# FFN weight tiles kept in HBM as bf16 in the first half of each FFN and read back by SyncE's queue in the second

## The chip, the cores and the metric

The kernel runs on the 8 cores of one Trainium2 chip, one sequence of the batch on each core, with no traffic between the cores. The metric is the device time of the slowest core, in microseconds (us); less is better.

## The reference, cut to what matters

One decoder layer in three parts: a SwiGLU FFN, a mixer (an RG-LRU group beside an HGRN2 group), and a second SwiGLU FFN, each with a norm before and after it and with a shift, scale and gate for each sequence (adaLN).

```python
def swiglu(h, w_gate, w_up, w_down):
    return (jax.nn.silu(h @ w_gate) * (h @ w_up)) @ w_down

mod = (jax.nn.silu(c) @ w_ada + b_ada).reshape(c.shape[0], N_MOD, 1, D_MODEL)
sh1, sc1, g1, shm, scm, gm, sh2, sc2, g2 = [mod[:, i] for i in range(N_MOD)]
h = modulate(rms_norm(x, ln_ffn1_pre), sh1, sc1)
x = x + 0.5 * g1 * rms_norm(swiglu(h, ffn1_w_gate, ffn1_w_up, ffn1_w_down), ln_ffn1_post)
...   # the mixer
h = modulate(rms_norm(x, ln_ffn2_pre), sh2, sc2)
x = x + 0.5 * g2 * rms_norm(swiglu(h, ffn2_w_gate, ffn2_w_up, ffn2_w_down), ln_ffn2_post)
```

The model width is 1024, the FFN width 2816. A core has a prompt of 2048 tokens (`T`) and 16 single-token samples (`NS`). All inputs and outputs are float32 in HBM; the matmuls take bf16 operands.

## The kernel before

`ffn` is called twice, the first time with `fi` 0 and the second with `fi` 1 and `last=True`; the mixer runs between them, and a barrier of all engines and DMAs stands after each part. The residual `xT` (features on partitions, tokens on the free axis) stays in SBUF throughout.

An FFN takes its 2048 tokens in two halves (`half` 0 and 1) of two blocks (`bi`) of 512 tokens. SBUF does not hold the weights, so each half loads all of them. In a half, 11 steps `jg` each use a tile of `w_gate` and one of `w_up` (1024 x 256, `wg` and `wu`, two buffers each). A step has two columns of 128 (`jj`) by two blocks, and each of these four is 8 matmuls for gate and 8 for up, 512 columns wide, then a Silu on ScalarE and a product on VectorE. Then 8 steps `dc` each use a tile of `w_down` (2816 x 128, `wd`, two buffers): 22 matmuls for each block. The first half also takes the 16 samples along, with small matmuls beside each step. After the down steps come the post norm and the residual add of the first block, the pre norm of the next half's two blocks, the post norm and add of the second block, and in the first half the samples' own post norm. In the second FFN each block's result is sent out from SyncE's queue as soon as it is done (line 498), and the samples' after them (line 513).

Weights are loaded by `kb.dma(pool, "w", ...)`: DMAs issued by GpSimd, which read float32 and write bf16 to SBUF. `load_gu(jg + 1)` stands at the start of step `jg`, `load_d(dc + 1)` at the start of step `dc`; a load waits until the matmuls that used its buffer before are done. In the first FFN GpSimd's queue also loads the adaLN weights `w_ada` in 72 pieces into a ring of three tiles `wada`: 16 pieces ahead of the FFN, then one after each of the (column, block) pairs (`mod_piece`, line 446), the last 12 of them in the second half. TensorE runs a piece's 8 small matmuls in order between the others.

Every engine works through its instructions in program order. `KB._deps` derives the waits from what each instruction reads (`R`) and writes (`W`), by tile or by slot of a tile (`Sl`), and the waits are put ahead of the instruction on its engine. Before the change SyncE issues nothing in the first FFN behind the inputs, and in the second only the outputs.

Of the kernel before, what the change touches and what calls it, by code (L numbers as in the profile page):

```python
# [7 lines left out]
BF16 = mybir.dt.bfloat16  # L8
# [8 lines left out]
NJ = DFF // 128  # L17
# [44 lines left out]
class KB:  # L62
# [95 lines left out]
            tok = (eng, eng.count + 1)  # L158
        self._register(tok, R, W)

    NCH = {"in": 8, "w": 8, "out": 8}

    def dma(self, qeng, chan, out, in_, R=(), W=()):
        if self.dry:
# [2 lines left out]
        self.rr[chan] = i + 1  # L167
        ch = self.chan(f"{chan}{i % self.NCH[chan]}")
        R = self._keys(R)
# [63 lines left out]
def build(stage=STAGE):  # L233
    nc = bass.Bass("TRN2", target_bir_lowering=False)
    es = contextlib.ExitStack()
    with es:
        _build(nc, es, stage)
    return nc


def _build(nc, es, stage):
    def DI(name, shape):
        return nc.dram_tensor(name, shape, F32, kind="ExternalInput").ap()

    def DO(name, shape):
        return nc.dram_tensor(name, shape, F32, kind="ExternalOutput").ap()
# [14 lines left out]
    h0T_d = DI("h0T", [512, NS])  # L261
    conv0T_d = DI("conv0T", [512, 3, NS])
    S0_d = DI("S0", [NS, 4, 128, 128])

    yT_d = DO("yT", [D, T])
    ysT_d = DO("ysT", [D, NS])
# [7 lines left out]
    kb = KB(nc, es)  # L274
    pe, act, dve, pool, sp = kb.pe, kb.act, kb.dve, kb.pool, kb.sp

    def SB(name, shape, dt=F32, stack=es):
        return stack.enter_context(nc.sbuf_tensor(name, shape, dt))
# [21 lines left out]
    for blk in range(4):  # L300
        kb.dma(sp, "in", xT[:, :, blk * 512:(blk + 1) * 512], xT_dv[:, :, blk * 512:(blk + 1) * 512],
               W=[Sl(xT, blk)])
# [55 lines left out]
    def ffn(l, fi, last):  # L358
        A, G, sh = Acoef[l], Gcoef[l], shift(l)
        with contextlib.ExitStack() as fs:  # L360
# [3 lines left out]
            wg = [SB(f"wg{fi}_{i}", [128, 8, 256], BF16, fs) for i in range(2)]  # L364
            wu = [SB(f"wu{fi}_{i}", [128, 8, 256], BF16, fs) for i in range(2)]
            wd = [SB(f"wd{fi}_{i}", [128, NJ, 128], BF16, fs) for i in range(2)]
# [18 lines left out]
            wg_v = wg_d[fi].rearrange("(c p) n -> p c n", p=128)  # L385
            wu_v = wu_d[fi].rearrange("(c p) n -> p c n", p=128)
            wd_v = wd_d[fi].rearrange("(j p) n -> p j n", p=128)
# [27 lines left out]
            for half in range(2):  # L415
# [4 lines left out]
                    for bi, blk in enumerate(blks):  # L420
                        prenorm(blk, bi)
                def load_gu(jg_):
                    kb.dma(pool, "w", wg[jg_ % 2][:], wg_v[:, :, jg_ * 256:(jg_ + 1) * 256], W=[wg[jg_ % 2]])
                    kb.dma(pool, "w", wu[jg_ % 2][:], wu_v[:, :, jg_ * 256:(jg_ + 1) * 256], W=[wu[jg_ % 2]])

                load_gu(0)
                for jg in range(NJ // 2):
                    wgb, wub = wg[jg % 2], wu[jg % 2]
                    if jg + 1 < NJ // 2:
                        load_gu(jg + 1)  # L430
                    for jj in range(2):
                        j = 2 * jg + jj
                        js = slice(jj * 128, (jj + 1) * 128)
                        for bi in range(2):
                            n = cnt["n"]
                            cnt["n"] += 1
                            pg, pu = pb[n % 2], pb[2 + n % 2]
                            for kcx in range(8):
                                kb.mm(pg[:], wgb[:, kcx, js], Sl(hT[bi].ap[:, kcx, :], bi), kcx == 0, kcx == 7)
                            for kcx in range(8):  # L440
                                kb.mm(pu[:], wub[:, kcx, js], Sl(hT[bi].ap[:, kcx, :], bi), kcx == 0, kcx == 7)
                            s = sg[n % 2]
                            kb.A(s[:], pg[:], AF.Silu)
                            kb.tt(Sl(actT[bi][:, j, :], j), s[:], pu[:], ALU.mult)
                            if fi == 0:
                                mod_piece([pb[5], pb[6], pb[7]])
                        if half == 0:
                            o = 64 + 32 * (j % 2)
                            psg = Sl(pb[4][:, o:o + NS], ("sg", j % 2))
                            psu = Sl(pb[4][:, o + NS:o + 2 * NS], ("su", j % 2))  # L450
                            for kcx in range(8):
                                kb.mm(psg, wgb[:, kcx, js], hsT[:, kcx, :], kcx == 0, kcx == 7)
                            for kcx in range(8):
                                kb.mm(psu, wub[:, kcx, js], hsT[:, kcx, :], kcx == 0, kcx == 7)
                            kb.A(sgs[:], psg, AF.Silu)
                            kb.tt(Sl(actsT[:, j, :], j), sgs[:], psu, ALU.mult)
                pend = []
                def load_d(dc_):
                    kb.dma(pool, "w", wd[dc_ % 2][:], wd_v[:, :, dc_ * 128:(dc_ + 1) * 128], W=[wd[dc_ % 2]])

                load_d(0)
                for dc in range(8):
                    wdb = wd[dc % 2]
                    if dc + 1 < 8:
                        load_d(dc + 1)
                    for bi in range(2):
                        m = cnt["m"]
                        cnt["m"] += 1
                        py = pb[5 + m % 2]
                        for j in range(NJ):  # L470
                            kb.mm(py[:], wdb[:, j, :], Sl(actT[bi][:, j, :], j), j == 0, j == NJ - 1)
                        while pend:
                            pend.pop(0)()
                        kb.A(Sl(yv[bi].ap[:, dc, :], *yv[bi].slots), py[:], AF.Copy)
                        s = sq[cnt["q"] % 4]
                        cnt["q"] += 1
                        kb.A(s[:], py[:], AF.Square)
                        pend.append(lambda s=s, bi=bi, dc=dc: kb.mm(pb[4][:, :] if bi == 0 else pb[7][:, :], ones_d[:],
                                                                   s[:], start=(dc == 0), stop=(dc == 7), inc=True))
                    if half == 0:  # L480
                        psy = Sl(pb[3][:, dc * NS:(dc + 1) * NS], ("ys", dc))
                        for j in range(NJ):
                            kb.mm(psy, wdb[:, j, :], Sl(actsT[:, j, :], j), j == 0, j == NJ - 1)
# [593 lines left out]
```

How the kernel before makes its waits and increments, by code:

```python
    def _wait(self, eng, need):  # L125
        for src, cnt in need.items():
            if eng.seen.get(src, 0) >= cnt:
                continue
            eng.h.wait_ge(src.sem, cnt * (16 if isinstance(src, _Chan) else 1))
            eng.seen[src] = cnt
# [15 lines left out]
    def op(self, eng, fn, R=(), W=(), inc=True):  # L146
        if self.dry:
            return
        R = self._keys(R)
        W = self._keys(W)
        self._wait(eng, self._deps(eng, R, W))
        ins = fn(eng.h)
        if inc:
            ins.then_inc(eng.sem, 1)
            eng.count += 1
            tok = (eng, eng.count)
        else:
            tok = (eng, eng.count + 1)
        self._register(tok, R, W)
# [64 lines left out]
    def finish(self):  # L224
        for ch in self.chans.values():
            if self.sp.seen.get(ch, 0) < ch.count:
                self.sp.h.wait_ge(ch.sem, ch.count * 16)
        for e in (self.pe, self.act, self.dve, self.pool):
            if e.count:
                self.sp.h.wait_ge(e.sem, e.count)
# [738 lines left out]
def barrier(kb):  # L969
    engs = [kb.pe, kb.act, kb.dve, kb.pool, kb.sp]
    for e in engs:
        for o in engs:
            if o is not e and o.count and e.seen.get(o, 0) < o.count:
                e.h.wait_ge(o.sem, o.count)
                e.seen[o] = o.count
        for ch in kb.chans.values():
            if ch.count and e.seen.get(ch, 0) < ch.count:
                e.h.wait_ge(ch.sem, ch.count * 16)
                e.seen[ch] = ch.count
    kb.res.clear()
```

## Time and profile before

| | |
|---|---|
| median of 3 runs | 2237.68 us (2231.44 to 2239.61) |
| the profiled execution: span of its slowest core (core 6) | 2245.6 us |
| spans of the eight cores in it | 2213.1 to 2245.6 us |
| busy in that span: TensorE matmuls | 1430.6 us, 64% |
| VectorE, ScalarE, GpSimd | 744.5, 661.5, 324.9 us |
| the DMAs that GpSimd issues (software queue) | 423712 packets, 130.31 MB, 56.2% of 16 engines' span |
| the DMAs that SyncE issues (hardware queue) | 30832 packets, 26.61 MB, 4.3% |

The profile is one execution on the slowest of the cores. The span runs from the core's first to its last instruction; no other time of that execution is known, so its own time is the span, 7.9 us above the median of the runs. Bytes are those written, so a weight tile counts with its bf16 size and is read with twice that. Busy time of TensorE is modelled from pipelined matmuls.

### The profile page before, as it was taken

What the parts mean: (1) busy time and instruction counts of PE and PEld (TensorE: products, weight loads), DVE (VectorE), ACT (ScalarE), POOL (GpSimd) and SP (SyncE); (2) the same over time, 40 slices, a digit from 0 to 9 for tenths busy, and PEclk for the clock granted to TensorE, in tenths of its full rate; (3) what the DMA queues carried; (4) which work ended last, traced back from release to release, by engine and by line L of the source; (5) the groups of instructions that cost most, each with busy time, mean ns of one, the idle gap of its engine ahead of it and who ended that gap; (6) DMA issues with size and microseconds to landing.
All of it is one profiled execution on the core that took longest, in us unless ns stands there. A gap on an engine that the chain in (4) does not pass through costs nothing.

```text
span 2245.6 us, 24311 instructions; the slowest of 8 cores (2213.1 to 2245.6 us)
## 1 busy us (share of the span) xinstructions
PE 1430.6 (64%) x8150; PEld 669.5 (30%) x8289; DVE 744.5 (33%) x1270; ACT 661.5 (29%) x1066; POOL 324.9 (14%) x358
## 2 busy tenths in 40 slices
PE   0178889469995022554463454555439999479993
PEld 0034444134442001231131122123114444134441
DVE  0122210332103152662566377176342210432203
ACT  0221111411122003444454354344451111511121
POOL 0222221021100311121120112111001111001110
PEclk9989999689998555776775777677669999689997
DMA  7969996467852956862552356353234557446763
GB/s 178 109 62 122 130 89 66 54 63 84 92 52 27 156 51 111 78 61 24 56 50 26 34 52 61 33 56 38 26 45 57 76 64 68 85 77 75 83 65 88
DMA packets 454663, 158.46 MB, mean 71 GB/s; under 512 B 338704, under 2 KB 446224, under 8 KB 454544
## 3 DMA queue, kind: packets, MB, share of 16 engines
q0 software_dynamic: 423712, 130.31, 56.2%
q1 hardware_dynamic: 30832, 26.61, 4.3%
q8 instruction: 69, 1.13, 0.2%
q14 instruction: 50, 0.41, 0.1%
HBM read 274.13 MB, written 13.05 MB: 128 GB/s over the span
## 4 chain that ended last, share of the span: by engine, by line
PE 53%; DMA 13%; DVE 13%; issue 9%; ACT 9%; SPq 1%; POOL 1%; DVEq 0%; ACTq 0%; POOLq 0%
PE pb L181 52%; DMA wada<-w_ada 7%; DVE tmp L209 3%; DVE xT_sb L197 3%; DMA w_ring<-w_in 3%; DMA wo<-w_out 2%; DVE mtmp L209 2%; SPq L175 1%; DMA wd<-w_down 1%; ACT hy L192 1%; DVE TL L209 1%; ACT T L192 1%; ACT L192 1%; PE pb L185 1%; DVE Zs L213 1%
## 5 line engine op out<-in xcount | busy, mean ns | idle before, releaser
L181 PE MATMUL pb<-hy,wg 128*128 128x512 bf16 x1361 | 336.2, 388 | 14.3 <-ACT hy L192 11.4
L181 PE MATMUL pb<-hy,wu 128*128 128x512 bf16 x1382 | 333.9, 382 | 1.6 <-issue 0.2
L181 PE MATMUL pb<-actT,wd 128*128 128x512 bf16 x1378 | 312.8, 382 | 13.0 <-DMA wd<-w_down 11.5
L197 DVE TENSOR_TENSOR actT<-sg,pb 128x512 bf16<-128x512 f32 x176 | 121.0, 688 | 502.9 <-PE pb L181 486.0
L192 ACT ACTIVATE sg<-pb 128x512 f32<-128x512 f32 x176 | 105.1, 597 | 469.4 <-PE pb L181 452.2
L181 PE MATMUL pb<-mhT,w_ring 128*128 128x512 bf16 x752 | 186.8, 410 | 59.5 <-ACT mhT L192 56.8
L181 PEld LDWEIGHTS pb<-hy,wu 128*128 128x128 bf16 x1408 | 139.1, 99 | 170.8 <-issue 8.3
L181 PEld LDWEIGHTS pb<-actT,wd 128*128 128x128 bf16 x1408 | 137.4, 98 | 175.7 <-issue 15.5
L181 PEld LDWEIGHTS pb<-hy,wg 128*128 128x128 bf16 x1408 | 133.8, 99 | 165.9 <-issue 23.3
L175 POOL DMA_DIRECT2D w_ring<-w_in x120 | 105.6, 882 | 445.0 <-PE pb L181 383.8
L209 DVE SCALAR_TENSOR_TENSOR tmp<-hy,Gcoef,rstd 128x512 f32<-128x512 f32 x64 | 47.7, 746 | 356.3 <-ACT rstd L192 356.3
L192 ACT ACT_TABLE_LOAD x50 | 64.2, 1283 | 248.4 <-PE pb L181 62.7
L181 PEld LDWEIGHTS pb<-mhT,w_ring 128*128 128x128 bf16 x768 | 79.0, 105 | 161.7 <-issue 87.5
L192 ACT ACTIVATE hy<-pb 128x512 f32<-128x512 f32 x64 | 38.2, 597 | 274.6 <-PE pb L181 268.8
L175 POOL DMA_DIRECT2D wada<-w_ada x72 | 63.5, 882 | 305.3 <-PE pb L181 304.4
L175 POOL DMA_DIRECT2D wg<-w_gate x44 | 38.6, 878 | 445.5 <-PE pb L181 411.8
L181 PE MATMUL pb<-sq,ones_d 128*128 128x512 bf16 x125 | 56.8, 483 | 65.5 <-ACT sq L192 65.5
L181 PE MATMUL pb<-siluT,wada 128*128 128x17 bf16 x576 | 25.2, 172 | 110.3 <-DMA wada<-w_ada 57.2
L181 PE MATMUL pb<-mixT,wo 128*128 128x512 bf16 x248 | 79.4, 470 | 24.1 <-DVE mixT L197 18.8
L175 POOL DMA_DIRECT2D wo<-w_out x40 | 35.0, 878 | 355.5 <-PE pb L181 355.4
L175 POOL DMA_DIRECT2D wd<-w_down x32 | 43.0, 1347 | 300.2 <-PE pb L181 300.2
L181 PE MATMUL pb<-qT,Sbf 128*128 128x64 bf16 x128 | 30.1, 235 | 87.2 <-ACT Sbf L192 87.2
(198 smaller groups left out, 1502.6 us busy)
## 6 DMA issues: line engine op xcount, KB each, us to landing
w_ring<-w_in POOLq DMA_DIRECT2D x120, 256.0 KB, 6.3
wg<-w_gate POOLq DMA_DIRECT2D x44, 512.0 KB, 7.5
wu<-w_up POOLq DMA_DIRECT2D x44, 512.0 KB, 8.8
wd<-w_down POOLq DMA_DIRECT2D x32, 704.0 KB, 8.4
wada<-w_ada POOLq DMA_DIRECT2D x72, 256.0 KB, 7.7
wo<-w_out POOLq DMA_DIRECT2D x40, 256.0 KB, 4.6
xT_sb<-xT SPq DMA_DIRECT2D x4, 2048.0 KB, 30.2
yT<-xT_sb SPq DMA_DIRECT2D x4, 2048.0 KB, 6.9
```

What stands on the lines that cost most here:

```text
L175: qeng.h.dma_start(out=_ap(out), in_=_ap(in_)).then_inc(ch.sem, 16)
L181: self.op(self.pe, lambda e: e.matmul(_ap(out), _ap(lhsT), _ap(rhs), start=start, stop=stop), R=[lhsT, rhs], W=[out], inc=inc)
L185: self.op(self.pe, lambda e: e.transpose(_ap(out), _ap(in_), _ap(ident)), R=[in_, ident], W=[out], inc=inc)
L192: self.op(self.act, lambda e: e.activation(out=_ap(out), in_=_ap(in_), func=func, **kw), R=[in_, bias, scale], W=[out])
L197: self.op(eng, lambda e: e.tensor_tensor(_ap(out), _ap(in0), _ap(in1), op), R=[in0, in1], W=[out])
L209: self.op(eng, lambda e: e.scalar_tensor_tensor(_ap(out), _ap(in0), _ap(sc), _ap(in1), op0, op1), R=[in0, sc, in1], W=[out])
L213: self.op(self.dve, lambda e: e.tensor_tensor_scan(_ap(out), _ap(d0), _ap(d1), _ap(init), op0, op1), R=[d0, d1, init], W=[out])
```

## The change

In the first half a weight tile is loaded as before, and as soon as it has landed SyncE issues a DMA that copies it, as bf16, into a tensor in HBM, one contiguous block for each tile. In the second half SyncE issues the load of that block into the same SBUF buffer (channel `ws`), and GpSimd issues no load of FFN weights. The order of the matmuls and the buffers are as they were.

```diff
-    NCH = {"in": 8, "w": 8, "out": 8}
+    NCH = {"in": 8, "w": 8, "out": 8, "ws": 8}
...
+    wg_s = [nc.dram_tensor(f"wg_keep{i}", [NJ // 2, 128, 8, 256], BF16, kind="Internal").ap() for i in range(2)]
+    wu_s = [nc.dram_tensor(f"wu_keep{i}", [NJ // 2, 128, 8, 256], BF16, kind="Internal").ap() for i in range(2)]
+    wd_s = [nc.dram_tensor(f"wd_keep{i}", [8, 128, NJ, 128], BF16, kind="Internal").ap() for i in range(2)]
...
                 def load_gu(jg_):
-                    kb.dma(pool, "w", wg[jg_ % 2][:], wg_v[:, :, jg_ * 256:(jg_ + 1) * 256], W=[wg[jg_ % 2]])
-                    kb.dma(pool, "w", wu[jg_ % 2][:], wu_v[:, :, jg_ * 256:(jg_ + 1) * 256], W=[wu[jg_ % 2]])
+                    for w_, v_, k_ in ((wg, wg_v, wg_s[fi]), (wu, wu_v, wu_s[fi])):
+                        b_ = w_[jg_ % 2]
+                        if half == 0:
+                            kb.dma(pool, "w", b_[:], v_[:, :, jg_ * 256:(jg_ + 1) * 256], W=[b_])
+                            kb.dma(sp, "out", k_[jg_], b_[:], R=[b_], W=[Sl(k_, jg_)])
+                        else:
+                            kb.dma(sp, "ws", b_[:], k_[jg_], R=[Sl(k_, jg_)], W=[b_])
...
                 def load_d(dc_):
-                    kb.dma(pool, "w", wd[dc_ % 2][:], wd_v[:, :, dc_ * 128:(dc_ + 1) * 128], W=[wd[dc_ % 2]])
+                    b_ = wd[dc_ % 2]
+                    if half == 0:
+                        kb.dma(pool, "w", b_[:], wd_v[:, :, dc_ * 128:(dc_ + 1) * 128], W=[b_])
+                        kb.dma(sp, "out", wd_s[fi][dc_], b_[:], R=[b_], W=[Sl(wd_s[fi], dc_)])
+                    else:
+                        kb.dma(sp, "ws", b_[:], wd_s[fi][dc_], R=[Sl(wd_s[fi], dc_)], W=[b_])
```

## Rows read from the trace of the kernel before

**Rows 1.** The page's head line.

```profile
span 2245.6 us, 24311 instructions; the slowest of 8 cores (2213.1 to 2245.6 us)
```

**Rows 2.** Busy time by stage: first FFN's first gate/up, second FFN's last down.

```profile
core 6: us, PE busy (x) PEld busy (x) DVE busy (x) ACT busy (x) POOL busy (x), PEclk, DMA share, GB/s
...
128.00:314.00 186.00, 165.64 (x1323) 82.89 (x1344) 40.07 (x108) 28.81 (x63) 52.63 (x61) 0.97 1.04 109
...
2130.00:2212.00 82.00, 80.86 (x370) 36.63 (x375) 0.69 (x1) 17.71 (x33) 8.05 (x6) 1.00 0.55 53
```

**Rows 3.** TensorE's waits (us, times, longest): 128 to 314; 464 to 706; 1683 to 1926.

```profile
PE pb L181 <- DMA wada<-w_ada: 18.6, 8, 6.4
...
PE pb L181 <- DMA wada<-w_ada: 3.6, 2, 2.5
...
PE pb L181 <- DMA wd<-w_down: 1.1, 2, 0.7
```

**Rows 4.** Chain that ended last, first FFN's first half: start, length, what.

```profile
185.19 9.32 DMA wada<-w_ada
...
194.65 4.22 PE pb L181 x40
...
201.13 10.53 DMA wada<-w_ada
```

**Rows 5.** TensorE's timeline at three waits: start, length, instructions, idle before.

```profile
177.11 0.37 PE L181 MATMUL pb<-siluT,wada 128*128 128x17 bf16 x8 [3.48 <-DMA wada<-w_ada]
177.33 3.48 PE L181 MATMUL pb<-hy,wg 128*128 128x512 bf16 x8
...
229.64 0.35 PE L181 MATMUL pb<-siluT,wada 128*128 128x17 bf16 x8 [2.25 <-DMA wada<-w_ada]
229.84 1.89 PE L181 MATMUL pb<-hy,wg 128*128 128x512 bf16 x8
...
401.64 6.38 PE L181 MATMUL pb<-actT,wd 128*128 128x512 bf16 x21 [2.85 <-DMA wd<-w_down]
```

**Rows 6.** Issue to landing, 180 to 300: wg, wu, wada, in this order.

```profile
DMA to landing us min/median/max: 6.5/7.6/8.0
...
DMA to landing us min/median/max: 8.7/9.7/10.7
...
DMA to landing us min/median/max: 4.8/8.3/11.2
```

**Rows 7.** The same chain, first FFN's down steps and second half.

```profile
346.43 10.41 PE pb L181 x67
...
389.01 12.27 DMA wd<-w_down
...
483.74 11.95 DMA wada<-w_ada
```

**Rows 8.** Issue to landing of wd, first halves: 336 to 385, 1862 to 1900.

```profile
DMA to landing us min/median/max: 7.3/7.5/7.7
...
DMA to landing us min/median/max: 7.9/9.1/10.4
```

**Rows 9.** Timeline of all engines where the second FFN's halves meet.

```profile
1941.02 35.60 SPq L175 DMA_DIRECT2D yT<-xT_sb  x2
...
1976.90 0.36 PE L181 MATMUL pb<-sqs,ones_d 128*128 128x16 bf16 x8 [23.40 <-DVE sqs L197]
1977.12 3.57 PE L181 MATMUL pb<-hy,wg 128*128 128x512 bf16 x8
...
1979.26 0.37 SPq L175 DMA_DIRECT2D ysT<-xsT_sb  x1
```

**Rows 10.** Issue to landing of the outputs: yT (four DMAs), then ysT.

```profile
DMA to landing us min/median/max: 6.8/6.9/8.9
...
DMA to landing us min/median/max: 6.5/6.5/6.5
```

**Rows 11.** Busy time by stage: inside one store of yT, nothing else moving.

```profile
1942.00:1948.00 6.00, 0.00 (x0) 0.00 (x0) 4.77 (x7) 4.86 (x8) 0.00 (x0) 0.50 0.93 347
```

## The prediction

> **What bounds the kernel now.** I read the page's head first, for the time against which the sum is made [rows 1]; then the busy time by stage, to see which stage has TensorE as its limit; then what TensorE waits for in each stage, and the chain of waits there; last the landing times of the weight loads and the timeline of the place where the two halves of the second FFN meet.
>
> The second halves, which the change relieves, have nothing to give. In the last down steps TensorE is busy 80.86 of 82 us at a granted clock of 1.00, the 2.4 GHz level, and its 370 matmuls come to 80.86 / 370 = 0.219 us each [rows 2]. In the second half of the first FFN TensorE waits for data 3.6 us in all, twice, for pieces of `w_ada` and never for an FFN weight [rows 3]. The casting loads there are long but hidden.
>
> The first half of the first FFN is the tight place. TensorE is busy 165.64 of 186 us and the 16 DMA engines are busy throughout (share 1.04; it passes 1 because durations of packets overlap) [rows 2]. TensorE waits 18.6 us there, 8 times, always for `wada` [rows 3]. The chain says why: at the start of a step GpSimd issues `wg`, `wu` and a `wada` piece, in this order; that piece lands 9.32 to 10.53 us later, 4.22 us of matmuls follow, and 201.13 - 194.65 - 4.22 = 2.3 us of issues come before the next piece goes out [rows 4]. So a delay of that piece passes straight into the step's length.
>
> **The change part by part.** Every term is against the profiled execution, 2245.6 us [rows 1], which is 7.9 us over the median of the runs, 2237.7; I move the difference over to the median.
>
> *Price of a write back.* No row of before shows a store of 4 KB per partition. The nearest is the store of `yT`: 347 GB/s at a share of 0.93, or 373 GB/s with all engines busy [rows 11]. A `wg` or `wu` tile of 524 KB then costs 1.4 us of all 16 engines, a `wd` tile of 721 KB 1.9 us.
>
> *Write back in the first FFN's gate/up steps.* The tiles are loaded as before, and each step adds two writes, 2.8 us of engine time, where the engines are already full. What counts is what gets ahead of the `wada` piece. `wg` lands 7.6 us after its issue, `wu` 9.7 and the piece 8.3 in the median, up to 11.2 for the first of a step [rows 6]; they are issued 0.9 us apart, so on a scale that begins with `wg`'s issue they land at about 7.6, 10.6 and 11 to 13. The write of `wg` can start some 3 us before the piece lands, that of `wu` hardly. Low end: no delay, because a share over 1 leaves room for overlap. High end: both writes ahead of the piece, 2.8 us. I take one, 1.4 us, in 9 steps (the 8 waits, and the one step where the piece lands just in time): 9 x 1.4 = 12.6 us. Longer waits also cost clock. After a wait of 3.48 us the next 8 matmuls took 3.48 us instead of 1.89; after 2.25 us they took 1.89 [rows 5]; after 2.85 us 21 took 6.38 instead of 21 x 0.219 = 4.6. So TensorE came back at the 1.2 GHz level after the two longer waits and not after the shortest. With 1.4 us more on top, I reckon that 4 of the 6 waits that are short now (8 in 18.6 us, of which 6.4 and 3.5 are the long ones) lose 1.6 us each: 6.4 us; the ends are 0 and 6 x 1.6 = 9.6. Together **+19 us**, from 0 to 9 x 2.8 + 9.6 = 35.
>
> The rule that speaks against the change here is in the Trainium skill, "DMA: Bandwidth & Descriptors", section "Issuing engines are not separate DMA queues": DMAs of SyncE and GpSimd run on the same 16 engines and interleave, so another queue saves only issue time. The share of 1.04 agrees that the engines are full. By the rule, taken strictly, both writes would be paid in full, and this term would be its high end; that is rival 2 below.
>
> *Write back in the other first-half steps.* In the second FFN's gate/up there is no `wada`, and TensorE waits for no `wg` or `wu` [rows 3]; 2.8 us more per step are hidden behind matmuls. In the down steps a `wd` load lands 7.3 to 7.7 us after issue in the first FFN and 7.9 to 10.4 in the second [rows 8], in a step of 10.41 us [rows 7]. The write starts after landing, about when the next load is issued and GpSimd is still making its descriptors, so they overlap little. In the first FFN 2.7 us or more are to spare, in the second at worst none, and 1.1 us are lost there already [rows 3]. I take **+1 us**; ends 0 and 10 (five loads delayed by a whole write). Should the cover go, `wd` becomes the wait of every step.
>
> *Waits removed in the second half.* GpSimd's queue keeps only `wada` there. Now it issues the second half's first four tiles right behind the last `wd`, which then lands after 12.27 us instead of 7.5 [rows 7, 8], TensorE waits 2.85 us and runs 6.38 - 4.6 = 1.8 us slow [rows 5]. After the change SyncE issues those loads, behind the write of that `wd` tile, so not before it has landed: **-4.5 us** (ends -4.6 and 0). The two waits for `wada` behind `wg` and `wu` (one landed after 11.95 us [rows 7]) go too: **-3.6 us** [rows 3] (ends -3.6 and -2). All other loads of the second halves were hidden and stay so. What GpSimd no longer issues frees an engine on which nothing waits.
>
> *SyncE's order at the middle of the second FFN.* Before, `wg` and `wu` for the second half had been loaded by GpSimd long ahead, and TensorE went from the samples' sums at 1976.90 straight into `wg` at 1977.12 [rows 9]. After the change these loads stand on SyncE behind the two stores of `yT` and the store of `ysT` in program order. The second `yT` goes out last among those at about 1976.2 (the two issues end at 1941.02 + 35.60 = 1976.62), `ysT` at 1979.26 [rows 9], so the first `wg` load is issued at 1979.7 at the earliest. A store of `yT`, 2.1 MB, needs 5.6 us at 373 GB/s and lands after 6.9 [rows 10], so 1.3 us of a landing are not transfer. Low end: the load overtakes all and takes 1.4 + 1.3 us, landing at 1982.4: +5 us. High end: it starts when both stores have landed, 1976.2 + 8.9 = 1985.1 and 1979.26 + 6.5 = 1985.8 [rows 9, 10], and lands at 1988.5: +11. Most likely packets of one queue go in the order of issue, and the load's go as soon as the stores' last have gone, 1.3 us before 1985.8: it lands at 1984.5 + 1.4, about 1986, **+9 us**. Behind the waiting load on SyncE there is only `wu`, which follows 1.4 us later, less than TensorE's 3.57 us for the first 8 matmuls. The first FFN has no such stores, so its second half's first tiles are loaded before they are needed.
>
> The Trainium skill, same page, section "Queues, rings and completion order", has each engine take descriptors in ring order, which would put `wg` behind the stores; no row here shows a load behind a store on that queue. Its section "Anatomy of one DMA" gives, for GpSimd's DMAs, some 2 us plus bytes / 436 GB/s: 3.2 us for this tile, an estimate by which the term would be +6 if nothing stood ahead.
>
> *Sum:* 19 + 1 - 4.5 - 3.6 + 9 = **+21 us**, 2266.5 for the profiled execution and 2259 against the median.
>
> **Rivals.**
> 1. *Not slower: the first-half writes cost nothing.* Place: the `wada` piece of each step. For it: the engine share passes 1, and the write of `wg` may start too late to matter. Against it: the engines are busy all the time there. Sum without that term and the +1: 9 - 8.1 = +1, and -3 with the low end at the middle of the second FFN: 2235 to 2239. It decides where the delay is under 0.1 us a step.
> 2. *The writes are paid in full* (the shared engines above): 35 + 5 - 8 + 9 = +41, 2279. For it: share 1.04. Against it: `wu` lands too late for its write to hit the piece.
> 3. *The `wd` loads become the bound in the first halves' down steps*, 14 steps with 1.9 us less 0.5 of slack each: +20 on top, 2279. Against it: 7.5 us of 10.41 in the first FFN.
> 4. *Faster by more than 0.5%* would take a second-half stage that its loads hold back; the waits there show none beyond the 8 us counted.
>
> **How the numbers follow.** Some 0.5%, 11 us, is what a measurement of this kernel can tell from no change. My forecast has 0.58, rival 1 (with cases between it and the forecast, up to +11) 0.24, rival 2 0.10, rival 3 0.06, rival 4 0.02. The range is 2242 to 2284: its low end stands between rival 1 and the forecast, its high end just past rivals 2 and 3; outside lie most of rival 1 and the sum of all high ends. Faster 0.02; same 0.24; slower 0.74.
>
> **What the profile after would show.** Right: longer waits for `wada` from 128 to 330 us, about 35 us in all with the clock loss; no wait for `wada` or `wd` around the first FFN's middle; TensorE waiting for a `wg` DMA of SyncE some 9 us where the second FFN's halves meet; second halves as dense as before. It is wrong if the waits for `wada` stay near 18.6 us, if `wd` waits appear in each down step, or if the first `wg` of the second FFN's second half is there when the samples' sums are.

## The result and the profile after

The changed kernel takes 2270.12 us against 2237.68 us, 1.0151 times the time before (95% interval 1.0116 to 1.0186): 32 us slower, where 21 us were predicted. The range, 2242 to 2284 us, holds it. Times and ratios of all runs leave out executions in which the cores of one die or of both ran at a lower granted clock (0.73 to 0.81 in place of 0.82), which came with every sort of kernel, and the profiled execution of e12 is one of these, so its stages are not read.

The profiled execution after is that of core 6 again. Its own time is 2270.12 us. First the page's head line, its two DMA queues (packets, MB, share of 16 engines' span) and its traffic with HBM.

```profile
span 2268.6 us, 24620 instructions; the slowest of 8 cores (2241.5 to 2268.6 us)
...
q0 software_dynamic: 332640, 95.70, 42.7%
q1 hardware_dynamic: 48112, 95.82, 12.7%
...
HBM read 239.52 MB, written 47.65 MB: 127 GB/s over the span
```

The last line in the kernel before:

```profile
HBM read 274.13 MB, written 13.05 MB: 128 GB/s over the span
```

GpSimd's queue lost 34.6 MB, SyncE's gained 69.2 MB: half of that written in the first halves, half read in the second. With HBM the sum is what it was, 287.2 MB: a weight was read twice in float32, and is now read once in float32, written once and read once in bf16. So the change takes 34.6 MB out of the second halves and puts as many into the first ones. The span grew by 23.0 us over [rows 1].

To find the place I cut each core's trace at its own matmuls. A *stage* is the time from the first `wg` matmul of a half to its first `wd` matmul (gate/up), from there to the last `wd` matmul (down), and so on, as a mean over the eight cores; this takes out that the cores differ by some 30 us. After minus before, in us:

| part | before | after | difference | predicted |
|---|---|---|---|---|
| first FFN, first half, gate/up ("the tight stage" below) | 200.5 | 224.1 | **+23.7** | +19 |
| first FFN, first half, down | 87.0 | 85.4 | -1.6 | -4.5, +1 for the writes |
| first FFN, second half, gate/up and down | 239.9 | 235.4 | -4.7 | -3.6 |
| second FFN, first half, gate/up and down | 254.8 | 252.9 | -1.9 | 0 |
| second FFN, last `wd` matmul of the first half to first `wg` of the second ("the middle") | 52.0 | 62.1 | **+10.1** | +9 |
| second FFN, second half | 233.5 | 233.1 | -0.4 | 0 |

With 2.5 us in the rest (before the first gate matmul, the mixer, the end) this is the +27.7 us of a mean core.

TensorE's waits for data in five stretches of the kernel after (us, times, longest; `sqs` and `sq` belong to the norms): most of the tight stage (127 to 331), the first FFN's first down steps (343 to 440), that FFN's second half (475 to 706), the second FFN's first half (1694 to 1940) and its second half (1999 to 2233).

```profile
PE pb L181 <- DMA wada<-w_ada: 26.7, 9, 4.6
...
PE pb L181 <- DMA wd<-w_down: 11.1, 5, 7.8
...
PE pb L181 <- DVE sqs L197: 23.1, 1, 23.1
...
PE pb L181 <- ACT sq L192: 3.9, 1, 3.9
...
PE pb L181 <- DMA wg<-wg_keep: 10.8, 1, 10.8
```

The waits for `wada` went from 18.6 to 26.7 us [rows 3], the two in the second half are gone, and one new wait stands at the middle. The 7.8 us among the `wd` waits are those for the first tile of the down steps (7.6 before) and belong to the tight stage; the other four come to 3.3 us.

Busy time by stage after: the tight stage, the second FFN's second half, and the end of its down steps.

```profile
core 6: us, PE busy (x) PEld busy (x) DVE busy (x) ACT busy (x) POOL busy (x), PEclk, DMA share, GB/s
127.00:343.00 216.00, 180.10 (x1362) 87.67 (x1385) 41.95 (x113) 31.68 (x68) 55.20 (x62) 0.92 1.11 144
...
1999.00:2233.00 234.00, 232.89 (x1050) 105.24 (x1069) 30.23 (x44) 43.86 (x76) 0.00 (x0) 0.99 0.21 70
2150.00:2232.00 82.00, 81.63 (x374) 37.16 (x380) 1.37 (x2) 16.88 (x31) 0.00 (x0) 1.00 0.16 54
```

The last half is what the change was to relieve: GpSimd rests and the DMA share is 0.21, but TensorE is as dense as in [rows 2] and takes as long. Over the whole tight stage the granted clock of the mean core fell from 0.96 to 0.92.

The chain that ended last, in the tight stage after (start, length, what):

```profile
185.52 11.77 DMA wada<-w_ada
...
197.43 4.22 PE pb L181 x40
...
203.91 11.21 DMA wada<-w_ada
...
215.26 5.91 PE pb L181 x40
```

It is the loop of [rows 4] with a piece that takes 11.2 to 11.8 us where it took 9.3 to 10.5. Behind one of the two waits the 40 matmuls take 5.91 us and not 4.22. The timeline shows both, SyncE's writes between them, and then the middle of the second FFN (start, length, instructions, idle before):

```profile
197.43 0.35 PE L181 MATMUL pb<-siluT,wada 128*128 128x17 bf16 x8 [2.80 <-DMA wada<-w_ada]
197.63 1.89 PE L181 MATMUL pb<-hy,wg 128*128 128x512 bf16 x8
...
210.61 0.32 SPq L175 DMA_DIRECT2D wg_keep<-wg  x1
...
213.78 0.32 SPq L175 DMA_DIRECT2D wu_keep<-wu  x1
...
215.26 0.35 PE L181 MATMUL pb<-siluT,wada 128*128 128x17 bf16 x8 [2.24 <-DMA wada<-w_ada]
215.46 2.97 PE L181 MATMUL pb<-hy,wg 128*128 128x512 bf16 x8
...
1987.04 0.39 SPq L175 DMA_DIRECT2D yT<-xT_sb  x1
...
1987.65 0.36 PE L181 MATMUL pb<-sqs,ones_d 128*128 128x16 bf16 x8 [23.68 <-DVE sqs L197]
...
1990.06 0.37 SPq L175 DMA_DIRECT2D ysT<-xsT_sb  x1
...
1990.53 1.46 SPq L175 DMA_DIRECT2D wg<-wg_keep  x1
...
1998.86 3.57 PE L181 MATMUL pb<-hy,wg 128*128 128x512 bf16 x8 [10.84 <-DMA wg<-wg_keep]
```

At the middle the load of `wg` is issued 2.9 us behind the samples' sums and lands 8.2 us later; before, the tile was there [rows 9].

From issue to landing in the tight stage, 180 to 315: `w_gate`, `w_up`, `w_ada`, and the writes `wg_keep` and `wu_keep`; last the loads of `wg_keep` in the second FFN's second half, 2010 to 2150.

```profile
DMA to landing us min/median/max: 5.8/8.3/9.3
...
DMA to landing us min/median/max: 8.0/10.7/11.5
...
DMA to landing us min/median/max: 5.5/11.4/13.2
...
DMA to landing us min/median/max: 6.9/7.2/8.1
...
DMA to landing us min/median/max: 6.0/6.7/7.4
...
DMA to landing us min/median/max: 3.2/3.3/4.0
```

Not only the piece is later than in [rows 6]; `wg` and `wu` are too, by 0.7 and 1.0 us, though a write is issued only when the tile that it copies has landed. That did not fit the picture behind the prediction, and the experiments follow it.

### The profile page after: what moved, and what is told of

The parts are those of the page before. It is cut to its first block, busy times and chain, and to the rows that moved or that the text cites. A ratio compares the mean times of both kernels' runs of the same rounds, so it can differ in the third digit from the quotient of the medians.

```text
span 2268.6 us, 24620 instructions; the slowest of 8 cores (2241.5 to 2268.6 us)
## 1 busy us (share of the span) xinstructions
PE 1434.6 (63%) x8150; PEld 671.1 (30%) x8289; DVE 745.2 (33%) x1270; ACT 661.9 (29%) x1066; POOL 265.5 (12%) x298
## 4 chain that ended last, share of the span: by engine, by line
PE 52%; DMA 14%; DVE 13%; issue 9%; ACT 9%; SPq 2%; POOL 0%; DVEq 0%; ACTq 0%; POOLq 0%
PE pb L181 52%; DMA wada<-w_ada 6%; DMA w_ring<-w_in 4%; DVE tmp L209 3%; DVE xT_sb L197 3%; DMA wo<-w_out 2%; SPq L175 2%; DVE mtmp L209 2%; DMA wd<-w_down 1%; ACT hy L192 1%; DVE TL L209 1%; ACT L192 1%; ACT T L192 1%; DVE Zs L213 1%; ACT Sbf L192 1%
## 5 line engine op out<-in xcount | busy, mean ns | idle before, releaser
L181 PE MATMUL pb<-hy,wg 128*128 128x512 bf16 x1361 | 340.6, 392 | 25.0 <-ACT hy L192 11.2
L181 PE MATMUL pb<-actT,wd 128*128 128x512 bf16 x1378 | 310.7, 380 | 12.6 <-DMA wd<-w_down 11.1
L192 ACT ACT_TABLE_LOAD x50 | 64.2, 1283 | 262.0 <-DVE e L209 61.4
L181 PE MATMUL pb<-mixT,wo 128*128 128x512 bf16 x248 | 73.6, 443 | 23.1 <-DVE mixT L197 18.7
L192 ACT ACTIVATE T<-pb 128x512 f32<-128x512 f32 x64 | 37.7, 596 | 135.8 <-PE pb L181 135.7
L185 PE MATMUL pb<-ident_bf,khT 128*64 128x128 bf16 x128 | 15.1, 312 | 91.4 <-DVE khT L197 91.4
```

Of the source, the lines that this page charges most:

```text
L181: self.op(self.pe, lambda e: e.matmul(_ap(out), _ap(lhsT), _ap(rhs), start=start, stop=stop), R=[lhsT, rhs], W=[out], inc=inc)
L185: self.op(self.pe, lambda e: e.transpose(_ap(out), _ap(in_), _ap(ident)), R=[in_, ident], W=[out], inc=inc)
L192: self.op(self.act, lambda e: e.activation(out=_ap(out), in_=_ap(in_), func=func, **kw), R=[in_, bias, scale], W=[out])
```

## The experiments

All in one table; times are medians, and those of the kernel before beside them were 2235.6 us (e1 to e4), 2237.4 (e5 to e8), 2235.9 (e9, e10) and 2236.3 (e11, e12). The last two columns are means over eight cores, as above.

| run | kernel | us | ratio to before (95%) | tight stage | middle |
|---|---|---|---|---|---|
| | before | 2237.68 | | 200.5 | 52.0 |
| | after | 2270.12 | 1.0151 (1.0116 to 1.0186) | 224.1 | 62.1 |
| e1 | in the first FFN only `wg` kept | 2262.8 | 1.0128 (1.0098 to 1.0158) | 215.9 | 61.6 |
| e2 | in the first FFN only `wu` kept | 2251.5 | 1.0080 (1.0058 to 1.0102) | 206.9 | 61.4 |
| e3 | after, first loads ahead of the stores | 2255.5 | 1.0104 (1.0078 to 1.0131) | 225.2 | 52.6 |
| e4 | after, pieces issued ahead of `wg`, `wu` | 2254.8 | 1.0095 (1.0066 to 1.0123) | 210.3 | 61.7 |
| e5 | after, ring of five pieces | 2241.2 | 1.0012 (0.9992 to 1.0032) | 199.9 | 62.2 |
| e6 | before, ring of five pieces | 2210.0 | 0.9874 (0.9845 to 0.9902) | 177.9 | 52.0 |
| e7 | copies stay inside SBUF | 2251.4 | 1.0076 (1.0049 to 1.0102) | 201.0 | 62.0 |
| e8 | e5 and e3 together | 2226.4 | 0.9954 (0.9930 to 0.9978) | 198.5 | 52.6 |
| e9 | reads from HBM in place of writes | 2273.1 | 1.0166 (1.0119 to 1.0213) | 223.1 | 61.5 |
| e10 | writes to another tensor in HBM | 2280.4 | 1.0199 (1.0128 to 1.0270) | 226.3 | 62.0 |
| e11 | e7 with the ring of five | 2220.2 | 0.9931 (0.9902 to 0.996) | 180.9 | 61.6 |
| e12 | e6, the change in the second FFN alone | 2205.4 | 0.9864 (0.9841 to 0.9888) | not read | not read |

**e1 and e2: which write costs.** In the first FFN's gate/up only one of the two tiles is written and read back; the other is cast in both halves.

```diff
-                        if half == 0:
+                        kept = fi == 1 or w_ is wg      # e2: w_ is wu
+                        if half == 0 or not kept:
                             kb.dma(pool, "w", b_[:], v_[:, :, jg_ * 256:(jg_ + 1) * 256], W=[b_])
-                            kb.dma(sp, "out", k_[jg_], b_[:], R=[b_], W=[Sl(k_, jg_)])
+                            if half == 0 and kept:
+                                kb.dma(sp, "out", k_[jg_], b_[:], R=[b_], W=[Sl(k_, jg_)])
```

> In the first FFN only the wg tiles are written back; its wu tiles are loaded with a cast in both halves, as before the change. The stage from the first gate matmul to the first wd matmul of the first FFN's first half took 200.5 us before and 224.1 after (mean of the 8 cores). My theory: the wg write alone gets ahead of the wada piece, so nearly all of the 23.6 us stay: 216 us or more. Rival, both writes are paid alike: about 212 us. Rival, the stage is long for another reason than the writes (GpSimd's loads wait for the writes to end): 224 us if the wg tile is the one waited for, else 200.

> The mirror image: in the first FFN only the wu tiles are written back. My theory, that the wu write starts too late to get ahead of the piece: the stage takes 200 to 206 us. Rival, both writes are paid alike: about 212 us. The two runs together also tell whether the two shares add up to the 23.6 us of the whole.

The tight stage gained 15.4 us from the write of `wg` and 6.5 from that of `wu`, 21.9 of 23.7 together. Both stages fall just outside what was expected of them (215.9 against 216 or more, 206.9 against 206 or less): the write of `wg` is the dearer one, as reckoned, but that of `wu`, which by the prediction can "hardly" start before the piece lands, isn't free.

**e3: the middle.** SyncE issues the second half's first two loads before the post norm, ahead of the block's stores.

```diff
-                load_gu(0)
+                if half == 0:
+                    load_gu(0)
...
+                if half == 0:
+                    for w_, k_ in ((wg, wg_s[fi]), (wu, wu_s[fi])):
+                        kb.dma(sp, "ws", w_[0][:], k_[0], R=[Sl(k_, 0)], W=[w_[0]])
```

> The changed kernel, but SyncE issues the first wg and wu load of a second half right behind the down steps, ahead of the stores of yT and ysT. My theory, that the wait of 10.1 us where the second FFN's halves meet is SyncE's order alone: the wait for wg is gone there and the kernel is 9 to 11 us faster than the changed one (2259 to 2261 us where that has 2270). Rival, the load is slow in itself or collides with the store of yT: 3 us or more of the wait stay.

The timeline of the middle in e3:

```profile
1984.63 0.36 PE L181 MATMUL pb<-sqs,ones_d 128*128 128x16 bf16 x8 [23.68 <-DVE sqs L197]
1984.84 3.57 PE L181 MATMUL pb<-hy,wg 128*128 128x512 bf16 x8
1987.04 0.37 SPq L175 DMA_DIRECT2D ysT<-xsT_sb  x1
1987.46 1.48 SPq L175 DMA_DIRECT2D wg<-wg_keep  x1
```

TensorE goes from the sums into `wg` without a wait; the load behind `ysT` is now that of the next step. The middle is 52.6 us long, 0.6 over before: the place of these two loads in SyncE's program order makes 9.5 of that term's 10.1 us. By the ratios e3 is 10.5 us faster than the changed kernel, as was expected.

**e4: the order within a step.** The changed kernel, with the step's `wada` piece issued ahead of `load_gu(jg + 1)`.

```diff
                 for jg in range(NJ // 2):
                     ...
+                    if fi == 0:
+                        mod_prefetch(mod_state["done"] + len(mod_state["ring"]))
```

> The changed kernel, but GpSimd issues the wada piece that a step needs ahead of the step's wg and wu loads, in place of behind them. My theory, that the writes hurt only by what gets ahead of that piece: the waits for wada in the first FFN's first half nearly vanish, the stage falls from 224 us to 183 to 192, and the kernel comes to about 2232 to 2240 us. Rival, the 16 DMA engines are simply full there, so that the writes must be paid wherever the piece stands: the stage stays over 205 us, with the wait moved to wg or wu.

The tight stage came to 210.3 us, the rival's range: the order gives back 14 of the 24 us, but not more. TensorE's waits there (core 7) show where the rest is:

```profile
PE pb L181 <- DMA wada<-w_ada: 18.3, 7, 5.2
```

They moved to the piece that now stands behind `wg` and `wu`. If a single late piece had been the matter, this order should have brought the stage below that of the kernel before. What the order alone would give the kernel before was not run.

**e5 and e6: is it latency?** A ring of five pieces asks for each piece two (column, block) pairs earlier. The two `wd` buffers, idle in that stage, serve as the two further places; so the last 12 pieces are all loaded after the down steps.

```diff
-                mod_state["ring"] = [SB(f"wada{i}", [128, 8, 128], BF16, fs) for i in range(3)]
+                mod_state["ring"] = [wd[i][:, 0:8, :] for i in range(2)] + \
+                    [SB(f"wada{i}", [128, 8, 128], BF16, fs) for i in range(3)]
...
+                if fi == 0 and half == 0:
+                    mod_state["cap"] = 72      # 60 until then
+                    mod_prefetch(60 + len(mod_state["ring"]))
```

> The changed kernel with five tiles in place of three for the pieces of w_ada; the two more lie in the wd buffers, which are free during the gate/up steps. Pieces are then asked for five blocks ahead, about 18 us, where the latest of them lands 11 to 13 us after its issue. Theory one, latency: the writes only make a piece late, and asked for earlier it is in time. The waits for wada in the first FFN's first half go (under 5 us in all), and the stage from the first gate to the first wd matmul falls from 224 us to 177 to 190 (the wait of 7.5 us for the first wd tile can go too, since GpSimd reaches that load sooner). Theory two, capacity: the 16 DMA engines have more to move in a step than fits into it; then a longer ring only moves the wait, and the stage stays at 205 us or more.

> The kernel before, with the same ring of five. Both theories expect its stage at 177 to 188 us in place of 200.5. Latency: within 5 us of the changed kernel with five tiles. Capacity: at least 15 us below it. Its time also says how much of any gain of the longer ring has nothing to do with the change: 2212 to 2225 us.

Without the writes (e6) TensorE waits for no load at all in the tight stage. Its waits (core 0, 120 to 300) and its busy time in 100 us of it:

```profile
PE pb L181 <- ACT hy L192: 5.7, 1, 5.7
```

```profile
180.00:280.00 100.00, 100.00 (x832) 50.98 (x831) 24.42 (x67) 17.92 (x39) 34.20 (x38) 1.00 1.36 133
```

With the writes (e5) the same ring leaves the stage at 199.9 us, 22.0 longer than in e6. The waits of e5 (core 4, 120 to 340) and the same 100 us:

```profile
PE pb L181 <- DMA wu<-w_up: 8.9, 6, 2.5
...
PE pb L181 <- DMA wada<-w_ada: 4.4, 4, 1.5
PE pb L181 <- DMA wg<-w_gate: 2.4, 1, 2.4
```

```profile
180.00:280.00 100.00, 84.37 (x674) 41.83 (x684) 20.18 (x55) 15.14 (x33) 28.46 (x33) 0.98 1.33 173
```

The stage lies between the two ranges of e5, but against e6 it sides with capacity. The longer ring takes 24.2 us off the changed kernel and 22.6 off the one before; the price of the writes stays, and now `wu` and `wg` are late as well: with the writes the loads as a whole are too slow for the stage. The DMA share is no sign of it. It is 1.36 where TensorE never waits and 1.33 where it waits all along. With 2210.0 us e6 is a little faster than was expected.

**e7, e9, e10: which resource.** SyncE's two transfers of a step keep their size and their moment, behind the landing of `wg` and `wu`, but go elsewhere: inside SBUF (e7), from HBM into SBUF (e9), from SBUF to another tensor in HBM (e10). Below are the lines that e7 adds; e9 and e10 change source and target, and all three cast `wg` and `wu` in both halves of the first FFN.

```diff
+                        if half == 0 and fi == 0:
+                            q_ = 2 * (jg_ % 2) + (w_ is wu)
+                            kb.dma(sp, "out", hy[:, 4096 + q_ * 1024:5120 + q_ * 1024].bitcast(BF16)
+                                   .rearrange("p (c n) -> p c n", n=256), b_[:], R=[b_], W=[Sl(hy, 2 + q_)])
```

> In the first FFN the wg and wu tiles are copied by SyncE's DMAs, with the same packets of 4 KB, into a part of SBUF that is idle then, and not to HBM; the second half of the first FFN loads wg and wu with a cast as before; nothing reads the copies. If the delay comes from the DMA engines that the copies share with the loads, the stage stays near the 224 us of the changed kernel (216 or more). If it comes from HBM, where eight cores now write while they read, it falls to about the 200 us of before (under 208).

> As the copy inside SBUF, with the same issue, size and packets of 4 KB, but each copy is a load: 128 rows of 4 KB of w_gate or w_up (float32) from HBM into the idle part of SBUF; nothing reads them. The copies inside SBUF left the stage from the first gate to the first wd matmul at 201 us, the writes to HBM make it 224, and of the 1.7 us by which the piece lands later behind the wg issue (13.5 after 11.8), 1.3 us are there already when wu lands. Theory one, HBM bandwidth, whatever its direction: the same bytes read cost what they cost when written, and the stage is at 216 us or more with wg and wu landing 0.7 and 1.3 us late. Theory two, it is the writing, which disturbs the reads in HBM: the stage stays at 200 to 206 us.

> As the copy inside SBUF, but the tiles of the first FFN are written into the HBM tensor of the output yT (which the last stores overwrite), 128 rows of 4 KB with a pitch of 8 KB, and not into a tensor of the program's own in one block; nothing reads them. If any write to HBM costs this, the stage is at 216 us or more, as after the change (224). If it is the place or layout of the program's own tensors that makes these writes dear, it stays at 200 to 208 us.

The tight stage is 201.0 us in e7, 223.1 in e9 and 226.3 in e10, against 200.5 without transfers and 224.1 in the changed kernel. TensorE's waits in e7 (core 1) and the busy time of 110 us of the stage:

```profile
PE pb L181 <- DMA wada<-w_ada: 11.3, 9, 2.6
```

```profile
180.00:290.00 110.00, 103.77 (x863) 51.94 (x861) 25.30 (x68) 18.52 (x40) 33.29 (x39) 1.00 1.36 196
```

The same two in e9 (core 2):

```profile
PE pb L181 <- DMA wada<-w_ada: 31.9, 9, 6.2
```

```profile
180.00:290.00 110.00, 92.13 (x711) 45.14 (x721) 22.11 (x59) 15.76 (x34) 29.21 (x34) 0.95 1.22 159
```

As many bytes moved by the same 16 engines cost 0.5 us when HBM has no part in them, and some 23 to 26 us when it has, whichever way they go. e7 also tells where the other waits went: its second half casts `wg` and `wu` on GpSimd's queue, and it gains 0.4 us in that stage where the changed kernel gains 4.2.

**e11: the same question with the ring of five.** e7 and e5 in one kernel.

> The kernel of e7 (in the first FFN's gate/up steps SyncE's transfers of wg and wu stay inside SBUF, into the idle half of the hy buffer, and nothing reads them; the second half of the first FFN casts wg and wu as before) with the ring of five wada pieces of e5. Stage = first gate matmul to first wd matmul of the first FFN, mean of eight cores. If traffic with HBM is what filled the stage of e5 (199.9 us against 177.9 us of e6), the copies inside SBUF cost nothing here either: stage 177 to 183 us, time about 2230 us or less. Rival, the core's own 16 DMA engines are the limit once the longer ring asks for more: stage 195 us or more, as in e5.

The stage is 180.9 us: of the 22.0 us between e5 and e6, 19.0 go when the transfers stay inside SBUF, and 3.0 remain. The DMA share rises to its highest (core 5):

```profile
180.00:280.00 100.00, 96.56 (x804) 48.45 (x802) 23.67 (x65) 16.71 (x37) 32.84 (x37) 1.00 1.41 195
```

**e8 and e12: two mendings together, and the change in the second FFN alone.** e8 is the changed kernel with the edits of e5 and e3. e12 keeps the change in the second FFN alone, on top of e6, with the edit of e3 there.

> The changed kernel with the ring of five and with the second half's first wg and wu loads ahead of the stores, the two mendings together. By the latency theory it loses the 10 us in the middle of the second FFN and some 35 us in the first half of the first FFN: 2217 to 2228 us, faster than the kernel before, and 3 to 8 us faster than the kernel before with five tiles, by the waits that the second halves and the last wd loads no longer have. By the capacity theory it stays over 2235 us.

> The kernel before with the ring of five wada pieces (e6), and the change in the second FFN alone, where SyncE issues the first wg and wu load of the second half ahead of the stores of yT and ysT. If the second FFN's halves are bound by TensorE, as the first and second halves' unchanged stages in the changed kernel say, writing back and reading back are worth nothing there: the ratio to before is that of e6 (0.987) within 0.2 points, about 2210 us, and the gate/up stages of the second FFN are the same within 0.5 us. Rival, the lighter second half is worth something (5 us or more better than e6) or the writes cost something (5 us or more worse).

e8 is 0.5% faster than before. Its 2226.4 us lie in the range of the latency theory, but not for that theory's reasons: the stage keeps 198.5 us, 26 less than after the change in place of some 35, and e8 is 16 us behind e6 where it was to be 3 to 8 us ahead.

e12 and e6 differ by 0.1 point, about 2 us, and their two intervals together leave some 8 us open: no gain or loss from keeping the second FFN's tiles shows, but one of 5 us is not excluded by these times. The expected stages of e12 could not be compared. The fastest kernels found are these two; the simpler one, the kernel before with five places in the ring, takes 2210 us, 1.3% less than before.

## Why the prediction came out as it did

*Write back in the first FFN's gate/up steps: +19 predicted, +23.7 measured.* The place and the way it passes into the step were right; the mechanism was not, so that the size came near is in part luck. The step "What counts is what gets ahead of the `wada` piece", priced at the 16 engines' time with one write of 1.4 us in front of it, failed: e7 puts as many bytes on the same engines, issued at the same place in a step, and the stage takes 201.0 us. What costs is more traffic with HBM (e9, e10). The share of 1.04, read as full engines, was no sign of it: e6 has 1.36 and TensorE waits for no load. Means over the eight cores' traces, in us after the issue of `wg`, of the steps that are issued from 140 us on:

| landed | before | after | e7 | e9 |
|---|---|---|---|---|
| `wg` | 7.53 | 8.30 | 7.51 | 8.46 |
| `wu` | 10.35 | 11.64 | 10.50 | 11.72 |
| the `wada` piece | 11.81 | 13.54 | 12.03 | 13.48 |
| the piece behind it | 13.28 | 16.57 | 14.79 | 16.57 |

Of the 1.73 us by which the piece is later, 1.29 are there when `wu` lands. The write of `wg` begins only at 8.30, that of `wu` behind that, so a part of the delay comes from other traffic than this step's own writes. Most of that part isn't the writes of the step before either: in 55 of these 65 steps no write of the same core is under way while `wg` is loaded, and `wg` still lands after 8.13 us, where it was 7.53; in e1 none of 64 steps has one under way, and it is 8.03. The writes of other cores are what is left as a likely source. That isn't shown, since the cores' traces have no common clock.

The price of the wait had two parts. Averaged over cores, the waits for `wada` grew from 11.8 to 26.1 us, +14.3 (12.6 predicted); and matmuls at the 1.2 GHz level, those that begin 0.35 to 0.52 us apart instead of 0.216, cost 12.8 us more than at the 2.4 GHz level, where it was 4.5: +8.3 (6.4 predicted). The remaining 1 us is spread. Core 6, from whose rows both were reckoned, is no mean core: before, it waited 18.6 us there where the other seven waited 9 to 12, and its own waits grew by 8.1 us, its stage by 16.3 (209.3 to 225.6). Both sizes are near for the mean, but the reading behind the second, that the longer waits lose the clock and the shorter don't, is not a rule: after 2.80 us the next 8 matmuls took 1.89 us, after 2.24 us they took 2.97, in one timeline.

*Write back in the other first-half steps: +1 predicted.* Nothing was lost in the second FFN (-0.3 and -1.6). The -1.6 is a relief that the prediction left at nothing: in its down steps the mean core waited 1.5 us for `wd` before, up to 3.8 us for the last tile, and 0.3 us after. In the first FFN's down steps, on core 6, `wd` landed 11.0 us after issue in the median where [rows 8] has 7.5, and was late by 0.5 to 1.2 us in four steps, so the cover of 2.7 us was used up there; of the other seven cores only one had such a wait, of 0.6 us.

*Waits removed: -8.1 predicted, -6.3 measured.* The `wada` waits of the second half, 2.7 us on the mean core, are gone on all cores (-4.2 for gate/up, -0.5 for down), and in e7, where `wg` and `wu` are still cast on GpSimd's queue there, they stay. The wait for the last `wd` went on all cores too, but -4.5 was mis-sized: it was read on core 6, where that wait was 2.85 us; three cores had none, the mean was 1.3, and the stage gained 1.6 us.

*SyncE's order at the middle: +9 predicted, +10.1 measured,* and gone in e3 (+0.6). The load was issued 0.5 us behind `ysT` and landed 8.2 us later, where those of the later steps take 3.3, so it stood behind the stores. Its packets say the same: the first goes at 1994.7 us, when the last of the second `yT` go (1994.8), and its 128th and last at 1997.4, 1.3 us before it lands at 1998.7. That last 1.3 us is what the forecast left out. It counted it at its low end (1.4 + 1.3) but not in its likely case; 1984.5 + 1.4 + 1.3 is 1987.2, or +10.

*The second halves have nothing to give:* right, within 0.4 us in the second FFN; the times of e12 don't contradict it.

The rival that the writes are free was wrong, and the rival that they are paid in full by engine time falls with e7. By the rule cited from the Trainium skill ("DMA: Bandwidth & Descriptors", "Issuing engines are not separate DMA queues") two queues share 16 engines; the runs don't contradict that, but the sharing cost 0.5 us (e7) and 3.0 us (e11) in a stage of 11 steps, at shares of 1.36 and 1.41.

How much traffic the stage bears can be estimated from its packets (mean core; the bytes of casting loads count twice, since they are read in float32). e6 moves 239 GB/s with HBM, and TensorE waits for no load; e5 moves 269, and all loads are late; e7 moves 267 too, but 50 of them inside SBUF. The changed kernel moves only 241 and waits all the same: with three places in the ring the landing time holds the loop, not the amount. In e6 the loads land even later than in the changed kernel (medians on core 0, for `wg`, `wu` and `wada`: 9.5, 12.6 and 12.5 us after issue, against 8.3, 10.7 and 11.4), and it costs nothing. The Trainium skill ("HBM Reference", "Specifications (TRN2)") has two cores share a domain's HBM and gives about 358 GB/s for each; by this estimate the tight stage of none of these runs came up to that. What sets the lower figure in e5, the HBM, the path to it or the casting loads' own pace beside other traffic, stays open.

## What to carry to other kernels

Ask first whether the relieved stage waits for what is taken away: here the second halves were bound by TensorE, and a write back put into the one stage that did wait for loads cost 24 us. Where a short ring of prefetched pieces sets a loop's length, more places in the ring (here two idle buffers, 22.6 us) come before a rearranging of its traffic (e4, 14 us in the changed kernel). Data kept in bf16 after one read in float32 saves HBM nothing when it is read back only once, as here. A load that moves to another queue takes a place in that queue's program order: put the first loads of a stage ahead of the stores that happen to stand there.

## What the runs showed of the hardware that was not expected

- Transfers of 1.05 MB a step inside SBUF cost 0.5 us in a stage of 200 us (e7), the same amount with HBM 22.6 us when read (e9) and 25.9 when written (e10).
- The engines' share passes 1 by much without harm: 1.36 in e6, where TensorE is busy 100 of 100 us. A share over 1 doesn't say that the engines are full.
- A write of 524 KB lands after 6.7 to 7.2 us in the tight stage, beside the casting loads; a `wd` tile, 721 KB, after 3.9 us in the first FFN's down steps.
- Single waits of 2.24 and 2.80 us left TensorE at the 1.2 GHz level and at the 2.4 GHz level, in this order: the length of one wait does not settle it.
